# Sparse attention: scores issued two steps at a time, at every even step

## The chip, the cores and the metric

The kernel runs on all 8 cores of one Trainium2 chip. Each core handles two of the 16 sequences on its own; the cores exchange nothing. The metric is the device time of the slowest core in microseconds: for the kernel before it is 2505.06 us, the median of 3 runs (2501.62 to 2506.35). All profile rows below are of core 0, the slowest core of the profiled execution.

## The reference

One decoder layer: two token mixers (sparse attention and differential attention) on the same input, merged by gates, then a SwiGLU FFN, each followed by a layer norm. The change is in the sparse attention, which has three branches for each query:

```
o_cmp, probs = compressed_attention(q_nsa, k_cmp, v_cmp)      # 127 compressed blocks
idx   = select_blocks(probs, S)                               # top 8 of 32 blocks
o_slc = selected_attention(q_rot, k_s, v_s, idx)              # causal, selected blocks only
o_win = window_attention(q_rot, k_w, v_w)                     # the last 512 positions
y_a   = gates[0] * o_cmp + gates[1] * o_slc + gates[2] * o_win
```

There are 8 heads of 64 dimensions in 2 groups; a sequence has 2048 positions. Each branch is a softmax over its own keys: scores, exponential, mask, and the product with the values.

## The kernel before, in words

A core works through its two sequences one after the other, each in six stages: input projection (np), sparse attention (na), differential attention (da), merge (mg), output projection (wo) and FFN (ff). Each engine has its instructions written out by hand in its own list and runs it strictly in that order; semaphores (`wait_ge(*at(name, point))`, `then_inc(*tick(name, point))`) join them.

The sparse attention of one sequence is a list of 248 steps (`nsa_steps`). A step holds scores of one head and 512 queries, up to 1024 columns of keys x queries in two of the eight PSUM banks. The segments in it are of the compressed ("cmp"), the window ("win") or the selected ("sel") branch. For each step n:
- TensorE computes the scores into banks 2 * (n % 2) and the next one (`scores`, L959). It first waits until the exponential of step n - 2, which read the same banks, is done (`nexp`).
- ScalarE takes the exponential into `PT[n % 6]` (L1052); GpSimd masks it where needed (L1074 to L1082).
- TensorE multiplies by the values (`values`, L979 and L982), three steps later, into accumulators in banks 4, 5 and 6. VectorE closes an accumulator when its last step is done.

Scores of the window branch use 64 rows of the array (`KW`), those of the selected branch 96 (`KE`, with block masks in rows 64 to 95), those of the compressed branch 128.

Into these steps the projection for the *next* stage is filled (`fill`, L1013 and L1021): 56 tiles of eight 512-column matmuls each into bank 7, cut into pieces of 4 + 4, of 2 + 2 + 2 + 2, or of 2 + 1 + 2 + 1 + 2, one piece in a step. A piece that is not a tile's last stands behind the values of its step; a tile's last piece stands ahead of the scores of its step. ScalarE copies the finished tile out of bank 7 (`dp_copy`, L1246, L1253, L1255), and in its list this copy stands ahead of the exponential of the same step n:

```
if st["fill"] and st["fill"][2] == 8:
    dp_copy(s, st["fill"][0])
act.wait_ge(*at("nqk", (s, n)))
```

Steps 44 to 75, 116 to 127 and 240 to 247 hold no such piece.

Of the kernel before, what the change touches and what calls it, by code (L numbers as in the profile page):

```python
# [179 lines left out]
class Marks:  # L180
# [13 lines left out]
    def tick(self, name, point, by=1):  # L194
        sem, of = self.sem(name), SEM_OF.get(name, name)
        self.count[of] += by
        self.values[name, point] = self.count[of]
        return sem, by
# [4 lines left out]
    def at(self, name, point):  # L203
        return self.sem(name), self.known.get((name, point), 1)
# [175 lines left out]
def emit(nc, es, known):  # L380
# [22 lines left out]
    def pb(i):  # L403
        return ps[:, i, :]
# [534 lines left out]
    def pe_na(s):  # L939
        steps = nsa_steps(s)  # L940

        def scores(n):
            st = steps[n]
            if st["unit_starts"]:
                pe.wait_ge(*at("maskv", st["unit"]))
            if n >= 2:
                pe.wait_ge(*at("nexp", (s, n - 2)))
            for kind, g, Q, hh, kb, c0, c1, off, mask, opens, closes in st["segs"]:
                bank = 2 * (n % 2) + off // 512
                h = g * 4 + hh  # L950
                if kind == "cmp":
                    left, right = (kcmpH if h % 2 else kcmpL)[g][:, :], QU[h // 2][:, Q * 512:Q * 512 + 512]
                elif kind == "win":
                    left = KW[g][0:64, kb * 128:(kb + 1) * 128]
                    right = Tq[h][0:64, Q * 512 + c0:Q * 512 + c1]
                else:
                    left = KE[g][0:96, kb * 128:(kb + 1) * 128]
                    right = Tq[h][0:96, Q * 512 + c0:Q * 512 + c1]
                mm = pe.matmul(pb(bank)[:, off % 512:off % 512 + c1 - c0], lhsT=left, rhs=right, start=True,  # L959
                               stop=True)  # L960
            mm.then_inc(*tick("nqk", (s, n)))

        def values(n):
            st = steps[n]
            if st["masked"]:
                pe.wait_ge(*at("nmask", (s, n)))
            else:
                pe.wait_ge(*at("nexp", (s, n)))
            for kind, g, Q, hh, kb, c0, c1, off, mask, opens, closes in st["segs"]:
                k1 = (s, g, Q, hh)  # L970
                if kind == "cmp":
                    sixth("cev", k1)
                elif opens and k1 != (s, 0, 0, 0):
                    pe.wait_ge(*at({"win": "wev", "sel": "sev"}[kind], head_before(k1)))
                for c in range(c0, c1, 128):
                    qb = c // 128
                    p_ = PT[n % NPT][:, off + c - c0:off + c - c0 + 128]
                    if kind == "cmp":
                        mm = pe.matmul(pb(6)[:, 97 * qb:97 * qb + 97], lhsT=p_, rhs=VC[g][:, 0:97], start=True, stop=True)  # L979
                    else:  # L980
                        acc, v0 = (5, 2) if kind == "win" else (4, 0)
                        mm = pe.matmul(pb(acc)[:, 65 * qb:65 * qb + 65], lhsT=p_, rhs=VSW[:, kb, v0 + g, 0:65],  # L982
                                       start=opens and c == c0, stop=closes and c + 128 == c1, skip_group_check=True)
            mm.then_inc(*tick("npv", (s, n)))
# [9 lines left out]
        def turns(st):  # L994
            if st["selT"] is not None:
                u = st["selT"]
                pe.wait_ge(*at("nsel", u))
                sixth("maskv", u)
                for i in range(4):
                    mm = pe.transpose(out=pbf(6)[0:32, 512 + i * 128:512 + (i + 1) * 128], in_=nsel[:, i * 32:(i + 1) * 32],  # L1000
                                      identity=ident[:])
                mm.then_inc(*tick("selT", u))

        def fill(st):

            m, k0, k1 = st["fill"]
            if k0 == 0 and m > 0:
                pe.wait_ge(*at("dun_a", (s, m - 1)))
            if m < NTT:
                if m == 0:  # L1010
                    pe.wait_ge(*at("wdv", s))
                for k in range(k0, k1):
                    mm = pe.matmul(pb(7), lhsT=xT[:, k, m * 128:(m + 1) * 128], rhs=wdv[:, k, :], start=k == 0,  # L1013
                                   stop=k == 7)
            else:
                u, tg = DP_TILES[m - NTT]
                i = DP_LOADS.index(u) % 3
                if k0 == 0 and tg == 0:
                    pe.wait_ge(*at(f"dwbuf{i}", (s, u)))
                for k in range(k0, k1):  # L1020
                    mm = pe.matmul(pb(7), lhsT=dwbuf[i][:, k, :], rhs=xT[:, k, tg * 512:(tg + 1) * 512], start=k == 0,  # L1021
                                   stop=k == 7)
            if k1 == 8:
                mm.then_inc(*tick("dproj", (s, m)))
# [3 lines left out]
        for n in range(len(steps) + 3):  # L1028
            st = steps[n] if n < len(steps) else {"fill": None}
            if st["fill"] and st["fill"][2] == 8:  # L1030
                fill(st)
            if n < len(steps):
                scores(n)
            if n >= 3:
                turns(steps[n - 3])
                values(n - 3)
            if st["fill"] and st["fill"][2] < 8:
                fill(st)
# [820 lines left out]
    def pe_program():  # L1859
        pe.wait_ge(*at("id", 2))  # L1860
        for s in range(NSEQ):
            pe_np(s)
            pe_na(s)
            pe_da(s)
            pe_mg(s)
            pe_wo(s)
            pe_ff(s)
# [73 lines left out]
```

## Time and profile before

| | |
|---|---|
| runs, median (lowest to highest) | 2505.06 us (2501.62 to 2506.35) |
| profiled execution, its own time | 2502.77 us |
| span of core 0 in it | 2501.2 us |
| spans of the eight cores | 2493.1 to 2501.2 us |
| mean granted TensorE clock, core 0 | 0.987 |
| TensorE, ScalarE, VectorE, GpSimd busy | 95%, 46%, 50%, 30% |

Busy shares are means over the whole span; a stretch of its own shows what limits it. A matmul's recorded time includes its way through the array, so two matmuls that follow each other overlap in the record: what a matmul costs in a row of many is the distance from its start to the next one's. The same holds for ScalarE's instructions, whose records overlap by up to 0.1 us.

### The profile page before, as it was taken

The page shows a single profiled execution, that of the slowest core. Times are in us where ns is not written, and L with a number is a line of the kernel's source. Part 1 is how long each engine was busy: PE and PEld are TensorE (multiplying, and loading weights), DVE is VectorE, ACT ScalarE, POOL GpSimd, SP SyncE. Part 2 cuts the span into 40 slices and gives each one's busy share as a digit, 9 for nine tenths or more (in the row PEclk, how much of TensorE's full clock was granted, in tenths as well). Part 3 has the DMA queues.
Part 4 walks back from the last instruction along what each step waited for, and adds up shares of the span by engine and source line. Part 5 has one row for each costly group of instructions (what it writes and reads, how often), then busy time and mean ns, then how long its engine had stood idle before and what let it go on. Part 6 is the DMA issues. An engine that isn't in the chain of part 4 may idle for free.

```text
span 2501.2 us, 47501 instructions; the slowest of 8 cores (2493.1 to 2501.2 us)
## 1 busy us (share of the span) xinstructions
PE 2365.3 (95%) x15904; PEld 1174.7 (47%) x15904; DVE 1244.6 (50%) x2676; ACT 1145.5 (46%) x1497; POOL 759.7 (30%) x1445
## 2 busy tenths in 40 slices
PE   6988999999999999999989998999999999999997
PEld 3544445555444344444435444555554444444443
DVE  4846553465687212211775665525566961122137
ACT  4268789878223210011424787888861241101112
POOL 2034443343125200010750444433331351001027
PEclk9999999999999999999999999999999999999999
DMA  9410221511525721051983002124124346202402
GB/s 226 75 18 10 35 31 21 94 27 23 125 35 123 135 42 18 9 88 18 254 168 66 8 13 44 27 44 73 25 37 112 66 110 97 43 1 40 74 18 118
DMA packets 155563, 161.98 MB, mean 65 GB/s; under 512 B 100928, under 2 KB 106560, under 8 KB 154816
## 3 DMA queue, kind: packets, MB, share of 16 engines
q0 software_dynamic: 51328, 74.30, 19.9%
q1 hardware_dynamic: 104000, 84.64, 13.2%
q8 instruction: 136, 2.23, 0.4%
q14 instruction: 99, 0.81, 0.1%
HBM read 191.76 MB, written 16.78 MB: 83 GB/s over the span
## 4 chain that ended last, share of the span: by engine, by line
PE 81%; DVE 6%; ACT 5%; issue 4%; DMA 3%; POOL 1%; DVEq 0%; ACTq 0%; POOLq 0%; SPq 0%
PE ps L1750 12%; PE ps L1725 12%; PE ps L1730 12%; PE ps L589 8%; PE ps L959 8%; PE ps L1021 5%; PE ps L1288 4%; PE ps L1303 3%; PE ps L982 3%; PE ps L1631 3%; ACT PT L1052 3%; PE ps L1270 2%; PE ps L1013 2%; PE ps L1497 2%; PE ps L1489 2%
## 5 line engine op out<-in xcount | busy, mean ns | idle before, releaser
L1052 ACT ACTIVATE PT<-ps 128x1024 bf16<-128x1024 f32 (+2 forms) x496 | 442.2, 935 | 66.1 <-PE ps L959 57.2
L1761 ACT ACTIVATE sgt<-ps 128x512 bf16<-128x512 f32 x176 | 105.2, 598 | 650.5 <-PE ps L1725 650.5
L1782 DVE TENSOR_TENSOR AT<-ps,sgt 128x512 bf16<-128x512 f32 x176 | 121.7, 691 | 458.0 <-PE ps L1730 453.9
L1725 PE MATMUL ps<-h1T,wgub 128*128 128x512 bf16 x1408 | 336.6, 382 | 12.3 <-DMA h1T<-hbf 9.1
L1730 PE MATMUL ps<-h1T,wgub 128*128 128x512 bf16 x1408 | 333.6, 380 | 0.0
L1750 PE MATMUL ps<-WDN,AT 128*128 128x512 bf16 x1408 | 304.5, 379 | 0.0
L1333 ACT ACTIVATE DT<-ps 128x1024 bf16<-128x1024 f32 (+1 forms) x288 | 267.1, 977 | 70.2 <-PE ps L1270 70.1
L1078 POOL TENSOR_SCALAR_AFFINE_SELECT PT<-PT 128x128 bf16<-128x128 bf16 x512 | 153.3, 322 | 285.2 <-ACT PT L1052 282.5
L1725 PEld LDWEIGHTS ps<-h1T,wgub 128*128 128x128 bf16 x1408 | 138.1, 98 | 182.0 <-issue 18.9
L1730 PEld LDWEIGHTS ps<-h1T,wgub 128*128 128x128 bf16 x1408 | 138.0, 98 | 167.8 <-issue 3.5
L1750 PEld LDWEIGHTS ps<-WDN,AT 128*128 128x128 bf16 x1408 | 137.8, 98 | 166.1
L1704 POOL DMA_DIRECT2D wgub<-wgu x44 | 31.9, 726 | 587.5 <-PE ps L1730 587.5
L982 PEld LDWEIGHTS ps<-VSW,PT 128*128 128x128 bf16 x3296 | 150.1, 98 | 98.6 <-issue 47.4
L982 PE MATMUL ps<-VSW,PT 128*128 128x65 bf16 x3296 | 174.4, 195 | 15.1 <-POOL PT L1082 5.8
L959 PE MATMUL ps<-Tq,KE 96*128 96x512 bf16 (+3 forms) x640 | 175.7, 356 | 10.8 <-ACT PT L1052 7.5
L1021 PE MATMUL ps<-xT,dwbuf 128*128 128x512 bf16 x640 | 175.9, 381 | 0.2
L1288 PE MATMUL ps<-VD,DT 128*128 128x129 bf16 x2176 | 166.3, 220 | 9.5 <-DVE ac L1402 6.2
L1288 PEld LDWEIGHTS ps<-VD,DT 128*128 128x128 bf16 x2176 | 132.3, 98 | 71.4 <-issue 43.7
L589 PE MATMUL ps<-xT,wbuf 128*128 128x512 bf16 x640 | 144.7, 386 | 17.1 <-DMA wbuf<-wn 11.0
L1303 PE MATMUL ps<-xT,mwbuf 128*128 128x512 bf16 x512 | 135.3, 379 | 5.7 <-ACT gth L1340 5.7
L589 PE MATMUL ps<-xT,mwbuf 128*128 128x512 bf16 x512 | 115.7, 379 | 0.4 <-issue 0.4
L1631 PE MATMUL ps<-WO,MT 128*128 128x512 bf16 x512 | 115.1, 379 | 0.0
(183 smaller groups left out, 3099.5 us busy)
## 6 DMA issues: line engine op xcount, KB each, us to landing
wgub<-wgu POOLq DMA_DIRECT2D x44, 512.0 KB, 6.1
z2acc<-x SPq DMA_DIRECT2D x32, 512.0 KB, 8.4
out<-z2acc SPq DMA_DIRECT2D x32, 512.0 KB, 2.9
mwbuf<-wgm POOLq DMA_DIRECT2D x48, 256.0 KB, 4.5
WDN<-wdn POOLq DMA_DIRECT2D x44, 256.0 KB, 14.5
xs<-x SPq DMA_DIRECT2D x16, 512.0 KB, 20.8
xf<-x SPq DMA_DIRECT2D x16, 512.0 KB, 5.2
wbuf<-wn POOLq DMA_DIRECT2D x20, 256.0 KB, 9.1
```

Source lines behind the costliest of these rows:

```text
L589: mm = pe.matmul(pb(bank)[0:width, :], lhsT=w[:, k, :], rhs=xT[:, k, tg * 512:(tg + 1) * 512], start=k == 0, stop=k == 7)
L959: mm = pe.matmul(pb(bank)[:, off % 512:off % 512 + c1 - c0], lhsT=left, rhs=right, start=True, stop=True)
L982: mm = pe.matmul(pb(acc)[:, 65 * qb:65 * qb + 65], lhsT=p_, rhs=VSW[:, kb, v0 + g, 0:65], start=opens and c == c0, stop=closes and c + 128 ...
L1021: mm = pe.matmul(pb(7), lhsT=dwbuf[i][:, k, :], rhs=xT[:, k, tg * 512:(tg + 1) * 512], start=k == 0, stop=k == 7)
L1052: act.activation(out=PT[n % NPT][:, 0:w], in_=ps[:, b:b + 2, :].rearrange("p b q -> p (b q)")[:, 0:w], func=AF.Exp, scale=0.125).then_inc( ...
L1288: mm = pe.matmul(pb(4 + i // 3)[:, i % 3 * 129:i % 3 * 129 + 129], lhsT=DT[n % NDT][:, p0:p0 + 128], rhs=VD[:, kb, st["H"], 0:129], start= ...
L1303: mm = pe.matmul(pb(7), lhsT=mwbuf[t % 4][:, k, :], rhs=xT[:, k, tg * 512:(tg + 1) * 512], start=k == 0, stop=k == 7)
L1333: act.activation(out=DT[n % NDT][:].rearrange("p (c q) -> p c q", c=2)[:, :, 0:w], in_=ps[:, b:b + 2, 0:w], func=AF.Exp, scale=0.125).then ...
L1631: mm = pe.matmul(pb(b + hf), lhsT=MT[:, kc, tt * 128:(tt + 1) * 128], rhs=WO[:, kc, hf * 512:(hf + 1) * 512], start=kc == 0, stop=kc == 7)
L1725: mm = pe.matmul(pb(b), lhsT=wgub[j % 3][:, k, 0:128], rhs=h1T[:, k, cs], start=k == 0, stop=k == 7)
L1730: mm = pe.matmul(pb(b + 1), lhsT=wgub[j % 3][:, k, 128:256], rhs=h1T[:, k, cs], start=k == 0, stop=k == 7)
L1750: mm = pe.matmul(pb(b + hf), lhsT=AT[:, jj, tt * 128:(tt + 1) * 128], rhs=WDN[:, jj, hf * 512:(hf + 1) * 512], start=jj == 0, stop=jj == 10)
```

## The change

In the loop of TensorE's list for the sparse attention the scores of steps n and n + 1 are issued together at every even n. At an odd n no scores are issued. All other calls in the loop keep their place, and the lists of ScalarE, VectorE, GpSimd and SyncE are the same as before. The waits inside `scores` are the same too: those of step n + 1 still wait for the exponential of step n - 1.

```diff
@@ -1029,8 +1029,10 @@
             st = steps[n] if n < len(steps) else {"fill": None}
             if st["fill"] and st["fill"][2] == 8:
                 fill(st)
-            if n < len(steps):
+            if n < len(steps) and n % 2 == 0:
                 scores(n)
+                if n + 1 < len(steps):
+                    scores(n + 1)
             if n >= 3:
                 turns(steps[n - 3])
                 values(n - 3)
```

TensorE's list before, around step 211 (first sequence, second group, head 4, the last 512 queries), begins with the scores of step 210. L959 are scores, L982 values of the step whose PT buffer is named (PT3 is step 207, PT4 step 208, and so on), L1021 pieces of the projection; x4 are a piece of step 210 and the last piece, of step 211.

```order
L959 MATMUL ps<-Tq4_88,KW1_95 128x512
L959 MATMUL ps<-Tq4_88,KE1_94 128x512
L982 MATMUL ps<-VSW_96,PT3_144 128x65 x6
L1021 MATMUL ps<-xT_54,dwbuf2_167 128x512 x4
L959 MATMUL ps<-Tq4_88,KE1_94 128x512 x2
L982 MATMUL ps<-VSW_96,PT4_145 128x65 x8
L959 MATMUL ps<-Tq4_88,KE1_94 128x512 x2
L982 MATMUL ps<-VSW_96,PT5_146 128x65 x8
L1021 MATMUL ps<-xT_54,dwbuf2_167 128x512 x2
L959 MATMUL ps<-Tq4_88,KE1_94 128x512 x2
```

The same place of TensorE's list in the changed kernel, from the scores of step 210 to those of steps 212 and 213:

```order
L959 MATMUL ps<-Tq4_88,KW1_95 128x512
L959 MATMUL ps<-Tq4_88,KE1_94 128x512 x3
L982 MATMUL ps<-VSW_96,PT3_144 128x65 x6
L1021 MATMUL ps<-xT_54,dwbuf2_167 128x512 x4
L982 MATMUL ps<-VSW_96,PT4_145 128x65 x8
L959 MATMUL ps<-Tq4_88,KE1_94 128x512 x4
```

The scores of step 211 have moved from behind the tile's end to ahead of it, and those of step 213 stand directly behind those of step 212. Between the tile's end and the scores of step 213 there stood a pair of scores, values, a pair of scores, values and a piece; now there stand values and one pair of scores.

The second place is one where a tile is cut into 4 + 4, at steps 139 to 141 (same group, third and fourth head, first 512 queries). TensorE's list before, from the scores of step 139 to the first of step 141:

```order
L1021 MATMUL ps<-xT_54,dwbuf0_165 128x512 x8
L959 MATMUL ps<-Tq6_90,KW1_95 128x256
L959 MATMUL ps<-Tq6_90,KE1_94 128x256
L959 MATMUL ps<-Tq6_90,KE1_94 128x384
L959 MATMUL ps<-Tq6_90,KE1_94 128x128
L982 MATMUL ps<-VSW_96,PT4_145 128x65 x4
L959 MATMUL ps<-Tq6_90,KE1_94 128x512
L982 MATMUL ps<-VSW_96,PT5_146 128x65 x8
L1021 MATMUL ps<-xT_54,dwbuf0_165 128x512 x8
L959 MATMUL ps<-Tq7_91,KW1_95 128x512
```

TensorE's list there in the changed kernel, from the tile that ends at step 139 to the one that ends at step 141:

```order
L1021 MATMUL ps<-xT_54,dwbuf0_165 128x512 x8
L982 MATMUL ps<-VSW_96,PT4_145 128x65 x4
L959 MATMUL ps<-Tq6_90,KE1_94 128x512
L959 MATMUL ps<-Tq7_91,KW1_95 128x512
L959 MATMUL ps<-Tq7_91,KW1_95 128x384
L959 MATMUL ps<-Tq7_91,KW1_95 128x128
L982 MATMUL ps<-VSW_96,PT5_146 128x65 x8
L1021 MATMUL ps<-xT_54,dwbuf0_165 128x512 x8
```

The scores of step 141 (three window segments) have moved ahead of the tile that ends at that step; those of step 139 are gone from this piece, since they stand ahead of the first tile.

## Rows read from the trace of the kernel before

**Rows 1.** The page, core 0: span, and busy time by engine.
```profile
span 2501.2 us, 47501 instructions; the slowest of 8 cores (2493.1 to 2501.2 us)
...
PE 2365.3 (95%) x15904; PEld 1174.7 (47%) x15904; DVE 1244.6 (50%) x2676; ACT 1145.5 (46%) x1497; POOL 759.7 (30%) x1445
```

**Rows 2.** Stretches of the first sparse attention; columns as in the first row.
```profile
core 0: us, PE busy (x) PEld busy (x) DVE busy (x) ACT busy (x) POOL busy (x), PEclk, DMA share, GB/s
134.00:201.00 67.00, 63.48 (x519) 31.45 (x518) 36.09 (x138) 46.19 (x62) 30.19 (x91) 0.92 0.11 19
201.00:229.00 28.00, 23.16 (x285) 14.06 (x281) 15.74 (x61) 25.41 (x30) 12.61 (x40) 1.00 0.10 11
...
317.00:432.00 115.00, 113.57 (x1132) 59.02 (x1132) 48.10 (x171) 99.10 (x117) 43.40 (x144) 0.97 0.17 25
```

**Rows 3.** Waits, 134 to 443 us: total us, times, longest.
```profile
ACT VD L1246 <- PE ps L1013: 11.5, 13, 2.4
...
PE ps L959 <- ACT PT L1052: 6.1, 22, 0.5
...
PE ps L1000 <- DVE ysum L1125: 2.8, 1, 2.8
...
PE ps L982 <- DVE rg L1108: 0.4, 1, 0.4
```

**Rows 4.** ScalarE by line and shape, 134 to 443 us: busy us, mean ns.
```profile
L1052 ACT ACTIVATE PT<-ps 128x1024 bf16<-128x1024 f32 x184 | 182.9, 1024 | 30.7 <-PE ps L959 26.7 <-PE ps L1000 2.0 <-PE ps L982 0.2
L1052 ACT ACTIVATE PT<-ps 128x512 bf16<-128x512 f32 x40 | 23.4, 598 | 2.9 <-PE ps L959 2.7 <-PE ps L982 0.2
L1052 ACT ACTIVATE PT<-ps 128x768 bf16<-128x768 f32 x24 | 19.6, 815 | 1.4 <-PE ps L959 1.4
```

**Rows 5.** Timeline of TensorE around step 211: start us, us.
```profile
398.41 1.02 PE L1021 MATMUL ps<-xT,dwbuf 128*128 128x512 bf16 x4
399.27 0.60 PE L959 MATMUL ps<-Tq,KE 96*128 96x512 bf16 x2
399.70 0.41 PE L982 MATMUL ps<-VSW,PT 128*128 128x65 bf16 x8
399.94 0.60 PE L959 MATMUL ps<-Tq,KE 96*128 96x512 bf16 x2
...
401.19 0.59 PE L959 MATMUL ps<-Tq,KE 96*128 96x512 bf16 x2
```

**Rows 6.** Timeline of ScalarE, same place.
```profile
399.52 0.59 ACT L1255 CAST QD<-ps 128x512 bf16<-128x512 f32 x1
400.02 1.02 ACT L1052 ACTIVATE PT<-ps 128x1024 bf16<-128x1024 f32 x1
```

**Rows 7.** Timeline of TensorE, a tile cut into 4 + 4 (ends at step 141).
```profile
309.35 1.89 PE L1021 MATMUL ps<-xT,dwbuf 128*128 128x512 bf16 x8
```

**Rows 8.** Timeline of ScalarE, same place.
```profile
311.33 0.59 ACT L1255 CAST KD<-ps 128x512 bf16<-128x512 f32 x1 [0.74 <-PE ps L1021]
311.93 1.02 ACT L1052 ACTIVATE PT<-ps 128x1024 bf16<-128x1024 f32 x1
```

**Rows 9.** Timeline of TensorE, window scores of step 209.
```profile
395.83 0.59 PE L1021 MATMUL ps<-xT,dwbuf 128*128 128x512 bf16 x2
396.36 0.61 PE L959 MATMUL ps<-Tq,KW 64*128 64x256 bf16 x4
396.90 0.42 PE L982 MATMUL ps<-VSW,PT 128*128 128x65 bf16 x8
```

**Rows 10.** Stretches with their granted clock (columns as in rows 2).
```profile
170.00:175.00 5.00, 4.64 (x16) 1.44 (x15) 3.36 (x11) 1.61 (x2) 0.29 (x1) 0.50 0.01 3
210.00:220.00 10.00, 8.10 (x98) 5.04 (x99) 4.86 (x19) 9.01 (x11) 4.64 (x14) 1.00 0.00 1
```

**Rows 11.** Timeline of TensorE at 172 us, four projection matmuls.
```profile
172.35 1.90 PE L1013 MATMUL ps<-wdv,xT 128*128 128x512 bf16 x4
```

**Rows 12.** Timeline of ScalarE in steps 242 to 246, without projection work.
```profile
435.72 4.85 ACT L1052 ACTIVATE PT<-ps 128x1024 bf16<-128x1024 f32 x5
```

## The prediction

> **What bounds the kernel now.** I read the page's first part first: TensorE is busy for 95% of the span, VectorE for 50%, ScalarE for 46% [rows 1]. The change touches only the sparse attention, which core 0 runs from 134 to 443 us (first sequence) and from 1367 to 1672 us (second), so I then cut the first of these into stretches [rows 2]. The stretch without projection work, 201 to 229 us, is ScalarE's: it is busy 25.41 of 28 us, TensorE 23.16. The others are TensorE's: 63.48 of 67 us and 113.57 of 115 us, with ScalarE at 69% and 86%. There is little slack on either side: TensorE waits for an exponential for only 6.1 us in the whole window [rows 3].
>
> I write S(n), V(n), F(n) for the scores, values and projection piece of step n, E(n) for ScalarE's exponential, and C for the copy that ScalarE makes of a finished projection tile. ScalarE's order is not changed: where F(n) ends a tile, C stands *before* E(n) in its queue. That is the fact on which this forecast rests. A wide E (1024 columns) takes 1.02 us, 768 columns 0.82, 512 columns 0.60 [rows 4]; C takes 0.59 [rows 6].
>
> **One tile end now.** The timeline at 398 to 401 us shows step 211, an end with a wide E [rows 5, 6]. The last four projection matmuls start at 398.41 and end at 399.43, C starts at 399.52 (0.09 later) and E(211) at 400.02, so it ends at 401.04; S(213), which needs its bank, starts at 401.19 (0.15 later). From the start of F(211), two matmuls (0.43) after 398.41, so at 398.84, this is 2.35 us. TensorE has meanwhile F(211), S(211), V(208), S(212), V(209), F(212). By starts a pair of 512-column matmuls is worth 0.43 us (399.27 to 399.70, 0.216 each) and eight value matmuls 0.24 (399.70 to 399.94), so this is 4 x 0.43 + 2 x 0.24 = 2.20 us. It covers the chain but for 0.15.
>
> **One tile end after the change.** S(211) is now issued together with S(210), ahead of F(210) and F(211). E(211) can't use that: it stands behind C, which still waits for the end of F(211). Between the start of F(211) and the wait of S(213), TensorE has left only F(211), V(208) and S(212): 0.43 + 0.24 + 0.43 = 1.10 us. The chain is as long as before, 2.35. So TensorE stands for 1.25 us instead of 0.15: **+1.10 us**. Behind the waiting S(213) stand V(209), F(212), V(210), F(213), all ready; nothing else is left to run. The next pair holds no end, and its S find their exponentials done: from S(213) to S(215) TensorE has S, V, F, V, F, S, again 4 x 0.43 + 2 x 0.24 = 2.20 us, and E(213) is done 0.60 + 0.15 + 1.02 + 0.15 = 1.92 us after S(213) starts. No second stall, and nothing that gives the first back.
>
> **How many.** There are 56 ends in a sequence. 52 lie on odd steps, 4 on even ones (steps 80, 90, 100 and 110). By the step tables of the code:
> - Tile ends with a two-matmul last piece on odd steps, wide E: 28 x 1.10 = 30.8 us.
> - The same with 768 columns (5): E is 0.20 shorter, the stall 1.05 less the at most 0.05 of today: 5 x 1.0 = 5.0. With 512 columns (1): 0.8.
> - Ends with a four-matmul last piece (steps below 20, and 128 to 143), 9 with a wide E. The eight matmuls of a tile start at 309.35 and end at 311.24, 0.16 more than 8 x 0.216; C starts at 311.33 and E at 311.93, when its scores are ready [rows 7, 8]. Once the scores are there beforehand, E starts with C's end, 0.50 after C's start [rows 6]. From the start of the last piece (half of the tile, 0.86 us): 0.86 + 0.16 + 0.09 + 0.50 + 1.02 + 0.15 = 2.78 us, against TensorE's 0.86 + V + S, some 1.35 us, since a neighbour step is often a narrow one. Stall 1.4, none now: 12.6 us. With 512 columns (9): E 0.42 shorter, 0.9 us: 8.1.
> - The even ends: the order C, E is now covered by two S, two V and a piece (1.77 against 1.92), but the next S of the pair waits for one more E. I put 0.45 us on each: 1.8.
> Sum 59.1 us for a sequence.
>
> **What comes off.** (1) A score of the window branch uses 64 rows of the array, everything around it 96 or 128. This costs time [rows 9]: two projection matmuls at 395.83 should be followed at 396.26, the 64-row scores start at 396.36; they are 512 columns in all (0.43), yet the values follow at 396.90, 0.54 later. So each way costs 0.1 us. In 16 pairs of a sequence two such scores now touch, which saves two switches: 16 x 0.2 = 3.2 us, of which some falls inside a stall; I take 2.5. The Trainium skill ("TensorEngine Tiling (Array Packing)", Key Properties) says that changing the tiling mode drains TensorE; taken alone, that rule makes this change a gain of 6.4 us over both sequences. The trace agrees with a cost, 0.1 us a switch. (2) Four times in the kernel TensorE waits for VectorE's selection of blocks, 2.8 us in one case of the first sequence [rows 3]. VectorE's part starts before the last one or two ends ahead of it, so these stalls fall into a wait that is there already: 2 us each, 4 us a sequence. (3) The other waits of V, for masks and for closed accumulators, are partly filled: 1 us. (4) Against this, in the 52 steps without projection work: after S(n+1) TensorE runs V and V, 0.91 us with the scores, and a new S is due every 0.97 us (five E in 4.85 us [rows 12]); a switch or a narrow E makes TensorE late by about 0.1. I add 1 us. Net 59.1 - 2.5 - 4 - 1 + 1 = 52.6 us a sequence, **105 us** for two.
>
> Everything behind the attention (differential attention, merge, FFN) keeps its order, and the DMA queues and VectorE, GpSimd and SyncE run the same lists with more time. I cost them at nothing; were they to lose, the wait would show there in the trace. The profiled execution took 2502.8 us (span 2501.2), the median of the runs is 2505.1. 2502.8 + 105 = 2608; the runs lie up to 2 us higher, so 2609.
>
> **Bounds.** The trace has no row of TensorE stopped in this way, so the stall itself is bounded: if a third is absorbed in today's waits the sum is 75 us (2580); if TensorE also loses 0.25 us at each of the 112 ends by late weight loads and restarts it is 133 us (2638).
>
> **The clock.** At 170 to 175 us the granted clock is 0.50, so at the 1.2 GHz level, after TensorE had waited for VectorE; at 210 to 220 us TensorE is busy 81% in many short pieces and the clock is 1.00, the 2.4 GHz level [rows 10]. After the change the work of four steps, 4 x 0.43 + 4 x 0.24 + 4 x 0.43 = 4.40 us, lies in 5.65 us, 78%: I take the clock as kept. In the four-piece stretches it is nearer 70%, which no row shows steadily.
>
> **The rivals.**
> - *Stalls mostly absorbed.* TensorE's waits in the window are of nine kinds, from 6.1 down to 0.4 us, 21 us together [rows 3]. If the stalls fill all of these in both sequences, 118 - 42 = 76 us are left (2579); with ScalarE's own idle time before its copies used too, some 50 (2553). Against it: most waits are in places without tile ends.
> - *The clock falls.* At the lower level four matmuls take 1.90 us, as long as eight at the upper [rows 7, 11]. If it falls in the four-piece stretches, 36 pairs with some 2.8 us of work each, and part of the stall is filled by it, some 2.2 us a pair come on top: 2690. The Trainium skill ("TensorE: Matmul & The Clock Gate", A second HAM failure mode: psum-queue depth-cycling) tells of a kernel whose short idles between groups made the clock swing between its levels; rows 10 speak against it here at 81%.
> - *Faster.* If ScalarE's copy did not hold E back, only the saved switches would be left: 32 pairs x 0.2 = 6.4 us, and the 12 us of TensorE's waits for exponentials that earlier scores might remove: 2487 to 2499. It decides as soon as the extra stall at an end is under 0.06 us. Against it stands the queue order C before E.
> - *No change* would need the stalls to be as large as these gains.
>
> **Chances.** The forecast 0.88; stalls mostly absorbed 0.05; the clock 0.03; faster 0.02; no change 0.02. A difference of 0.2% (5 us) is about what a measurement can tell here. So slower 0.96, same 0.02, faster 0.02. The range 2575 to 2640 holds the forecast's own bounds; the rivals are left out.
>
> **What would show it.** In the changed kernel's trace TensorE's waits for ScalarE before the scores (L959) should grow from 6 us to some 55 in the window, about 50 of them near 1.2 us; ScalarE's idle time before its copies (11.5 us before L1246 now [rows 3]) should grow too, by about 0.4 us a copy; the attention should end near 495 us instead of 443, and the rest of the kernel keep its length. The steps without projection work should keep their 0.97 us. I am wrong if E(n) runs before C, if the pair after an end recovers the stall, or if the clock falls.

## The result, and the profile after

The changed kernel takes 2589.88 us (median of 4 runs, 2586.46 to 2593.49), against 2505.06 us for the kernel before: a ratio of 1.0342 with a 95% interval of 1.0319 to 1.0364. It is slower by 85 us; 105 were forecast (2609, range 2575 to 2640). All figures here are of runs in which no die ran slow; with one slow run counted in, the kernel before has a median of 2505.7, from which the 84 us of the expectations below come.

The page of the changed kernel, core 5 (its slowest), answers to [rows 1]:

```profile
span 2586.8 us, 47501 instructions; the slowest of 8 cores (2577.0 to 2586.8 us)
...
PE 2366.4 (91%) x15904; PEld 1175.0 (45%) x15904; DVE 1242.8 (48%) x2676; ACT 1139.9 (44%) x1497; POOL 751.7 (29%) x1445
```

Every engine's instruction count is that of before, and so is its busy time but for 8 us at most (GpSimd); TensorE's share fell from 95% to 91%. No work was added, so the 85 us are waiting. The list of waits in the changed kernel, 134 to 490 us (total us, times, longest), says who waits; it answers to [rows 3]:

```profile
PE ps L959 <- ACT PT L1054: 57.9, 74, 1.4
...
ACT VD L1248 <- PE ps L1013: 25.8, 16, 3.9
```

TensorE's wait for an exponential ahead of the scores grew from 6.1 to 57.9 us in this sequence, and ScalarE's wait ahead of its copy of a projection tile from 11.5 to 25.8. Each waits for the other in turn. (ScalarE's lines are numbered two higher now, L1054 for L1052.)

The timeline of TensorE at step 211 of the changed kernel (start us, us), the place of [rows 5]:

```profile
435.64 0.82 PE L959 MATMUL ps<-Tq,KE 96*128 96x512 bf16 x3
436.30 0.34 PE L982 MATMUL ps<-VSW,PT 128*128 128x65 bf16 x6
436.48 1.02 PE L1021 MATMUL ps<-xT,dwbuf 128*128 128x512 bf16 x4
437.34 0.41 PE L982 MATMUL ps<-VSW,PT 128*128 128x65 bf16 x8
437.58 0.60 PE L959 MATMUL ps<-Tq,KE 96*128 96x512 bf16 x2
439.25 0.59 PE L959 MATMUL ps<-Tq,KE 96*128 96x512 bf16 x2 [1.07 <-ACT PT L1054]
...
442.14 1.03 PE L1021 MATMUL ps<-xT,dwbuf 128*128 128x512 bf16 x4
```

and that of ScalarE there, the place of [rows 6]:

```profile
436.18 1.02 ACT L1054 ACTIVATE PT<-ps 128x1024 bf16<-128x1024 f32 x1 [1.07 <-PE ps L959]
437.60 0.59 ACT L1257 CAST QD<-ps 128x512 bf16<-128x512 f32 x1 [0.39 <-PE ps L1021]
438.08 2.94 ACT L1054 ACTIVATE PT<-ps 128x1024 bf16<-128x1024 f32 x3
```

Read them together. S(211) is in the first row (the last two of its three matmuls) and ends at 436.46. ScalarE is still in E(210) then, until 437.20. E(211) could start there, but the copy stands ahead of it, and ScalarE sits idle for 0.39 us, until the tile has ended at 437.50. So E(211) starts at 438.08 only, and S(213) at 439.25. The last piece F(211) starts two matmuls (0.43) after 436.48, at 436.91; to S(213) that is 2.34 us, where the forecast has 2.35. From 437.58 on TensorE has 0.43 us of scores, then nothing: by starts it stands 1.24 us (the 1.07 in brackets counts from the recorded end of the scores, 0.17 later). The four projection matmuls at 442.14 are the same place one tile on, 5.66 us after those at 436.48; the forecast has 5.65.

The table below gives where the time went. It is the time from the start of one step's exponential to that of another, first sequence, median over the eight cores. The stall of an end shows two steps on, so that of a stretch's last end falls into the next stretch. (Medians of parts do not add up exactly; the whole attention took 305.5 us before and 348.8 after in the first sequence, 301.2 and 344.4 in the second.)

| steps | what lies in them | before | after |
|---|---|---|---|
| 0 to 20 | 10 ends, four-matmul pieces | 30.4 | 40.8 |
| 20 to 24 | a block selection, 1 end | 11.3 | 7.5 |
| 24 to 44 | 5 ends, two-matmul pieces | 22.8 | 27.9 |
| 44 to 76 | no projection work | 30.9 | 31.7 |
| 76 to 80 | no end | 5.4 | 5.4 |
| 80 to 96 | 2 even and 2 odd ends | 17.5 | 19.1 |
| 96 to 116 | 2 even and 2 odd ends | 24.0 | 25.8 |
| 116 to 128 | no projection work | 14.8 | 13.4 |
| 128 to 144 | 8 ends, four-matmul pieces | 24.3 | 31.7 |
| 144 to 148 | a block selection, 1 end | 10.2 | 7.8 |
| 148 to 176 | 7 ends, two-matmul pieces | 32.7 | 39.2 |
| 176 to 208 | 8 ends, the same | 36.7 | 44.7 |
| 208 to 240 | 8 ends, the same | 38.0 | 45.6 |
| 240 to 247 | no projection work | 6.7 | 6.7 |

What follows the attention did not change: 924.4 us before and 923.2 after between the two attentions, 831.3 and 831.2 behind the second (medians over the cores).

### The profile page after: what moved, and what is told of

It reads as the page before. It is cut to its first block, busy times and chain, and to the rows that moved or that the text cites. A ratio compares the mean times of both kernels' runs of the same rounds, so it can differ in the third digit from the quotient of the medians.

```text
span 2586.8 us, 47501 instructions; the slowest of 8 cores (2577.0 to 2586.8 us)
## 1 busy us (share of the span) xinstructions
PE 2366.4 (91%) x15904; PEld 1175.0 (45%) x15904; DVE 1242.8 (48%) x2676; ACT 1139.9 (44%) x1497; POOL 751.7 (29%) x1445
## 4 chain that ended last, share of the span: by engine, by line
PE 77%; ACT 8%; DVE 7%; issue 5%; DMA 2%; POOL 0%; DVEq 0%; ACTq 0%; POOLq 0%; SPq 0%
PE ps L1752 12%; PE ps L1727 11%; PE ps L1732 11%; PE ps L589 8%; PE ps L959 6%; ACT PT L1054 6%; PE ps L1021 5%; PE ps L1290 4%; PE ps L1305 3%; PE ps L982 3%; PE ps L1633 3%; PE ps L1272 2%; PE ps L1013 2%; PE ps L1499 2%; PE ps L1491 2%
## 5 line engine op out<-in xcount | busy, mean ns | idle before, releaser
L1054 ACT ACTIVATE PT<-ps 128x1024 bf16<-128x1024 f32 (+2 forms) x496 | 440.4, 937 | 92.2 <-PE ps L959 90.9
L1727 PE MATMUL ps<-h1T,wgub 128*128 128x512 bf16 x1408 | 335.6, 382 | 11.9 <-DMA h1T<-hbf 9.3
L959 PE MATMUL ps<-Tq,KE 96*128 96x512 bf16 (+3 forms) x640 | 166.8, 358 | 56.7 <-ACT PT L1054 54.9
L982 PEld LDWEIGHTS ps<-VSW,PT 128*128 128x128 bf16 x3296 | 148.7, 99 | 81.7 <-issue 23.0
L1021 PE MATMUL ps<-xT,dwbuf 128*128 128x512 bf16 x640 | 174.5, 379 | 0.0
L982 PE MATMUL ps<-VSW,PT 128*128 128x65 bf16 x3296 | 167.1, 196 | 4.1 <-DVE ytmp L1175 1.8
L589 PE MATMUL ps<-xT,wbuf 128*128 128x512 bf16 x640 | 146.0, 388 | 14.8 <-DVE Rr L644 8.6
L959 PE MATMUL ps<-Tq,KW 64*128 64x512 bf16 x448 | 90.2, 304 | 42.7 <-ACT PT L1054 37.7
```

What stands on the lines that cost most here:

```text
L589: mm = pe.matmul(pb(bank)[0:width, :], lhsT=w[:, k, :], rhs=xT[:, k, tg * 512:(tg + 1) * 512], start=k == 0, stop=k == 7)
L1054: act.activation(out=PT[n % NPT][:, 0:w], in_=ps[:, b:b + 2, :].rearrange("p b q -> p (b q)")[:, 0:w], func=AF.Exp, scale=0.125).then_inc( ...
L1727: mm = pe.matmul(pb(b), lhsT=wgub[j % 3][:, k, 0:128], rhs=h1T[:, k, cs], start=k == 0, stop=k == 7)
```

## The experiments

Two theories. A: the copy stands ahead of E(n) in ScalarE's list, so a tile's end holds E(n) back, and what TensorE has left to do until it needs E(n) decides how long it stands. B: issuing the scores in pairs is itself the cost, whatever ScalarE's order.

**e1, the copy behind the exponential**

```diff
         for n, st in enumerate(steps):
             b, w = 2 * (n % 2), st["width"]
-            if st["fill"] and st["fill"][2] == 8:
-                dp_copy(s, st["fill"][0])
             act.wait_ge(*at("nqk", (s, n)))
...
                            scale=0.125).then_inc(*tick("nexp", (s, n)))
+            if st["fill"] and st["fill"][2] == 8:
+                dp_copy(s, st["fill"][0])
```

> The changed kernel (scores in pairs at every even step), with one more edit: in ScalarE's list the copy of a finished projection tile stands behind the exponential of its step, not ahead of it. Theory A (the copy ahead of E(n) ties the exponential to the end of the tile, and that is the stall): with the scores of step n there early, E(n) can run before the tile ends, at S(n+2) TensorE waits some 0.2 us instead of 1.25, and the next tile's first piece finds bank 7 free (the copy ends about 1.64 us after the last piece starts, the piece is issued at 1.97). The time falls by nearly all of the 84 us, to 2485 to 2505 us; TensorE's waits for exponentials before L959 fall from 57.9 us to under 15 us. Rival B (issuing scores in pairs is itself the cost: a single pair of score banks filled in a lump leaves ScalarE without work): the time stays at 2575 to 2595 us, whatever the order of the copy.

Measured: ratio to the kernel before 1.0055 (1.0040 to 1.0070), so 71 of the 85 us are gone. The stretches with odd ends alone are within 0.6 us of their times before: 30.5, 22.8, 24.0, 32.7, 37.3 and 37.8 us (steps 0 to 20, 24 to 44, 128 to 144, 148 to 176, 176 to 208, 208 to 240). The wait list of e1, 134 to 480 us:

```profile
PE ps L959 <- ACT PT L1052: 8.3, 23, 0.6
...
PE ps L1021 <- ACT draw L1255: 3.7, 4, 1.2
```

The timeline of ScalarE in e1, steps 210 to 213, shows the mended queue:

```profile
406.25 1.94 ACT L1052 ACTIVATE PT<-ps 128x1024 bf16<-128x1024 f32 x2 [0.59 <-PE ps L959]
408.07 0.59 ACT L1257 CAST QD<-ps 128x512 bf16<-128x512 f32 x1
408.54 1.97 ACT L1052 ACTIVATE PT<-ps 128x1024 bf16<-128x1024 f32 x2
```

E(210) and E(211) run in one go, and the copy comes after them. A holds: the pairs are all there and the stall is not. But the time missed the expected 2505 by 12 us, and the second wait row says where a part of it lies: at the *even* ends of steps 80 to 116, where the scores stand behind the tile, a late copy makes the next tile wait for its bank. Steps 80 to 96 took 20.2 us there (17.5 before), 96 to 116 took 27.9 (24.0). And steps 44 to 76, with no copy at all, took 33.3 us instead of 30.9.

**e2, the same edit in the kernel before** (the diff of e1's ScalarE list, with TensorE's list unchanged).

> The kernel before (scores one step at a time), with only ScalarE's order changed: the copy of a finished tile behind the exponential of its step. Theory A: here the scores of step n stand behind the tile's end, so E(n) can't start earlier, and the copy now waits for it; the next tile's first piece waits for the copy, some 1.0 us at each of 56 ends (less where E is narrow). I expect 2580 to 2610 us: neither the order of the scores nor that of the copy is good or bad alone. Rival B (the copy's place ahead of E costs by itself, in both kernels): this one gets faster than 2505 us.

Measured: 1.0355 (1.0333 to 1.0376), 2590.7 us, inside the expected range. TensorE at the end of step 211's tile in e2:

```profile
443.11 0.59 PE L1021 MATMUL ps<-xT,dwbuf 128*128 128x512 bf16 x2 [0.88 <-ACT QD L1255]
```

The next tile's first piece waits for the copy, which waits for an exponential whose scores stand behind the tile. So the rival named in this expectation, that the early copy costs by itself in both kernels, falls. Each order of ScalarE's list fits one order of TensorE's: copy first with scores behind the end, copy last with scores ahead of it.

**e3 and e4, the two halves of the change.** A function `paired(n)` says where n and n + 1 go together (shown against the changed kernel):

```diff
+        def paired(n):
+            end = steps[n + 1]["fill"] is not None and steps[n + 1]["fill"][2] == 8
+            return not end          # e3; e4 returns end
...
-            if n < len(steps) and n % 2 == 0:
+            if n < len(steps) and (n % 2 == 0 or not paired(n - 1)):
                 scores(n)
-                if n + 1 < len(steps):
+                if n % 2 == 0 and paired(n):
                     scores(n + 1)
```

> Scores in pairs at even steps, but not where step n+1 ends a projection tile: there (52 of 124 pairs a sequence) one step at a time as before. Theory A: no stall is added. What is left is the saved switching of 64-row scores, 11 pairs of the 16, 0.2 us each in two sequences = 4.4 us off, and 0.75 us a sequence lost in the steps without projection work: 2500 to 2506 us. The gain of 3 to 4 us at the two block selections of a sequence should be gone too. Rival B (pairs as such cost): 72 of 124 pairs are left, so some 49 of the 84 us: 2550 us.

> Scores in pairs only where step n+1 ends a projection tile (52 pairs a sequence), one step at a time elsewhere. Theory A: the whole loss is here, 2580 to 2600 us, and the time between the scores of step 20 and those of step 24 still shrinks from 11.3 us to about 7.5, if the stalls ahead of it fill TensorE's wait for the block selection and keep the clock up. Rival B (pairs as such cost): 52 of 124 pairs, so some 35 of 84 us: 2540 us.

Measured: e3 1.0135 (1.0115 to 1.0156, two runs), 34 us; e4 1.0247 (1.0228 to 1.0265), 62 us. Neither theory as I had put it expected either: e3 took 2536.6 us, where A has 2500 to 2506 and B 2550, and e4 2565.6 us, where A has 2580 to 2600 and B 2540. Their wait lists (e3 first, then e4, 134 to 480 us):

```profile
PE ps L959 <- ACT PT L1058: 27.5, 60, 0.8
```

```profile
PE ps L959 <- ACT PT L1058: 34.7, 76, 1.5
```

In the four-piece stretches every odd step is an end, so TensorE's list there is that of before in e3 and that of the changed kernel in e4, and the times follow: 30.5 and 24.3 us, and 40.9 and 31.7. In the two-piece stretches both cost, 36.1 and 35.7 us for steps 148 to 176 against 32.7 before and 39.2 after. What I had missed is the pair *behind* an end. With S(211) back behind the tile, S(213) still stands directly behind S(212), so TensorE has F, S, V, S = 3 x 0.43 + 0.24 = 1.53 us against the chain's 2.35, not 2.20. In e4 S(213) is behind V and F again, but S(211) is gone from the cover: 2 x 0.24 + 3 x 0.43 = 1.77 us. So the four kernels are four doses of one thing. Over the 23 ends of steps 148 to 240:

| kernel | work until S(n+2) | added stall by rows | measured for an end |
|---|---|---|---|
| before | 2.20 us | 0 | 0 |
| e4 | 1.77 | 0.43 | 0.52 |
| e3 | 1.53 | 0.67 | 0.56 |
| after | 1.10 | 1.10 | 0.96 |

The last column is the growth of the three stretches divided by 23 (11.9, 12.8 and 22.1 us). The order is as the rule says, but the steps are not even: e3 cost 0.11 less than by rows and e4 0.09 more, and the two are close to each other. Why was not tried apart. The sharper form of A was made from these two runs; e5 tests it.

**e5, the pairs at odd steps**

```diff
+        def together(n):
+            return n % 2 == 1 and n + 1 < len(steps) and not steps[n + 1]["unit_starts"]
...
-            if n < len(steps) and n % 2 == 0:
+            if n < len(steps) and not together(n - 1):
                 scores(n)
-                if n + 1 < len(steps):
+                if together(n):
                     scores(n + 1)
```

> The scores in pairs at every odd step n (n and n+1 together; step 0 and the steps that start a unit with selected blocks alone), ScalarE's order as before. So the scores of a step that ends a tile stand behind the tile again. Theory A in its sharper form (an end costs by what TensorE still has to do between the tile's last piece and the scores that need E(n), against 2.35 us of copy and exponential): 2.20 us of work are back ahead of S(n+2), but S(n+3) now stands directly behind S(n+2) and needs E(n+1), done 0.5 us later. So half a stall at the 34 ends with a two-matmul piece in a sequence, about +0.5 each, and none in the four-piece stretches, which keep 30.4 and 24.3 us as in the kernel before: 2520 to 2540 us. Rival B (pairs as such cost 0.35 us each): 2575 to 2595 us, and the four-piece stretches are longer too.

Measured: 1.0131 (1.0108 to 1.0154), 2538.7 us, so 33 us against the expected 15 to 35. 117 pairs a sequence against the changed kernel's 124, at two fifths of the loss: B falls. Steps 128 to 144 took 24.1 us, as before. Steps 0 to 20 took 27.5 us in the first sequence (30.4 before) and 29.7 in the second (28.5 before), longer there, against the expectation. A part of both differences is the clock: in the second sequence of the kernel before four cores with a granted clock of 1.00 took 27.8 us, four with 0.96 or 0.97 took 29.2 to 29.4, and in e5 seven cores kept 1.00 in the first sequence and three in the second. The two-piece ends cost 0.35 us each over steps 148 to 240 (8.0 us for 23), less than the 0.5 expected. TensorE's waits in e5, 134 to 450 us:

```profile
PE ps L959 <- ACT PT L1057: 22.9, 49, 1.5
```

**e6 and e7, each end with the order that fits it** (e7 with the loop of e3)

```diff
+            if st["fill"] and st["fill"][2] == 8 and n % 2 == 0:
+                dp_copy(s, st["fill"][0])            # ahead of the exponential
...
+            if st["fill"] and st["fill"][2] == 8 and n % 2 == 1:
+                dp_copy(s, st["fill"][0])            # behind it
...
+        def paired(n):                               # e7 alone
+            return steps[n]["fill"] is not None
```

> The changed kernel with the copy behind the exponential only where a tile ends at an odd step (scores issued early); at the four even ends of a sequence, where the scores stand behind the tile, the copy stays ahead. In e1 the stretch of steps 80 to 116 took 6.5 us longer than in the kernel before, and TensorE waited there for the copy before L1021. Theory A: these 6 us a sequence go, 2500 to 2508 us; the stretch of steps 44 to 76 without projection work stays 0.7 to 2.4 us longer. If instead the late copy itself is the cost there (ScalarE near its limit), the stretch 80 to 116 keeps more than 3 of the 6.5 us: 2508 to 2517 us.

> As e6, and one step at a time in the 52 steps without projection work. Theory A with the clock: the stretch of steps 44 to 76 goes back to 30.7 to 30.9 us with the granted clock at 1.00; the whole lies 1.5 to 5 us below e6, at 2497 to 2505 us, near the kernel before. If the longer stretch 44 to 76 comes from late copies ahead of it and not from the pairs in it, nothing is gained against e6.

Measured: e6 1.0025 (1.0012 to 1.0038), 2509.7 us, and e7 1.0023 (1.0011 to 1.0035), 2507.3 us, both some 2 us above the range that A gave them; the stretches tell more. In e6 steps 96 to 116 fell from 27.9 to 24.1 us, the kernel before's time, and 80 to 96 from 20.2 to 18.9: 5.1 of e1's 6.6 us excess are gone, so the late copy at even ends was most of it (1.5 us are left, where the other reading wanted over 3). The other excess, steps 44 to 76, is for its larger part the clock. First the changed kernel on core 5, its columns as in [rows 2]:

```profile
212.00:230.00 18.00, 14.04 (x176) 8.24 (x176) 10.00 (x34) 16.17 (x19) 9.37 (x31) 1.00 0.04 9
230.00:236.00 6.00, 4.60 (x58) 2.52 (x56) 2.67 (x11) 5.42 (x7) 1.74 (x6) 1.00 0.01 3
236.00:244.00 8.00, 7.52 (x57) 3.98 (x57) 4.77 (x21) 5.77 (x7) 2.77 (x9) 0.57 0.09 18
```

the same stretch on its core 0:

```profile
236.00:244.00 8.00, 6.66 (x81) 3.63 (x78) 5.59 (x24) 7.09 (x9) 3.42 (x11) 1.00 0.09 18
```

then e7, with one step at a time there:

```profile
197.00:229.00 32.00, 26.79 (x323) 16.02 (x322) 19.22 (x74) 29.30 (x34) 15.25 (x50) 1.00 0.05 11
```

With pairs TensorE on core 5 was busy 78% and 77% of the two first windows, in lumps with waits of 0.2 to 0.6 us between them (one of 0.86 at the start), and then the granted clock fell to 0.57, mostly the 1.2 GHz level, for 8 us. Only some cores lose it. In the changed kernel five of eight kept a clock of 1.00 and took 31.7 us in the first sequence; the three where it fell took 33.4, 33.4 and 34.6 (31.5 against 33.4, 33.4 and 34.4 in the second). So the pairs themselves cost 0.8 us here and a fallen clock 1.7 to 2.9 more. In e1 and e6 it fell in 13 of 16 cases (eight cores, two sequences), in e8 below in 14. In the six kernels with single steps there, e7 and the kernel before among them, it fell in none of 96, and e7 took 30.9 and 30.7 us, exactly as before. What decides whether it falls where there are pairs is not shown. The Trainium skill ("TensorE: Matmul & The Clock Gate", A second HAM failure mode: psum-queue depth-cycling) tells of frequent short idles between groups of matmuls that make the clock swing; here the trace agrees on the cores where it fell. Yet e7 as a whole gained next to nothing on e6. Steps 116 to 128 hold no projection work either, and there single steps took 15.2 us, pairs 13.3.

**e8, pairs only in the steps without projection work** (`paired(n)` returns `steps[n]["fill"] is None`, ScalarE as before).

> Scores in pairs only in the 52 steps without projection work, one at a time elsewhere, ScalarE's order as before. Theory A: no tile ends there, so no stall; the stretch of steps 44 to 76 grows by 0.7 us if the clock holds and by 2.4 us where it falls: 2503 to 2508 us. Rival B (pairs as such): 26 of 124 pairs, 18 of 84 us, so 2520 us.

Measured: 1.0022 (0.9999 to 1.0044), not to be told from no change. The parts can be told: steps 44 to 76 took 33.3 us (+2.4, of which 1.7 where the clock fell), steps 116 to 128 took 12.7 us (14.8 before). B's 18 us are excluded. The gain at 116 to 128 begins in GpSimd's list. Its timeline in the kernel before:

```profile
280.05 0.80 POOL L1078 TENSOR_SCALAR_AFFINE_SELECT PT<-PT 128x128 bf16<-128x128 bf16 x3 [0.17 <-ACT PT L1052]
280.79 2.15 POOL L1232 DMA_DIRECT2D mwbuf<-wgm  x4
282.90 0.57 POOL L1240 DMA_DIRECT2D dwbuf<-wd  x1
283.44 0.34 POOL L1078 TENSOR_SCALAR_AFFINE_SELECT PT<-PT 128x128 bf16<-128x128 bf16 x1
283.69 1.05 POOL L1082 TENSOR_SCALAR_AFFINE_SELECT PT<-PT 128x128 bf16<-128x128 bf16 x4
```

GpSimd issues five weight loads, 2.7 us, ahead of the mask of step 119. V(119) waits for that mask until 284.65. One step at a time, S(123) stands behind V(119) and starts at 285.01, though its banks have been free since 282.85, the end of E(121), and ScalarE runs dry. V(119), S(123) and E(123) in the timeline of the kernel before, then a window with its granted clock:

```profile
284.65 0.55 PE L982 MATMUL ps<-VSW,PT 128*128 128x65 bf16 x8 [1.98 <-POOL PT L1082]
285.01 1.04 PE L959 MATMUL ps<-Tq,KE 96*128 96x512 bf16 x2
286.21 1.02 ACT L1052 ACTIVATE PT<-ps 128x1024 bf16<-128x1024 f32 x1 [2.36 <-PE ps L959]
282.00:289.00 7.00, 4.94 (x42) 2.80 (x43) 1.73 (x6) 4.27 (x5) 2.75 (x8) 0.76 0.97 143
```

After the wait of 1.98 us two scores take 1.04 us instead of the 0.59 or 0.60 of [rows 5]: the clock has fallen too. In pairs S(123) goes out with S(122), ahead of V(119).

**e9 and e10, the useful part alone.** e9 is the kernel before with `paired(n)` returning `116 <= n < 128`; e10 has `116 <= n < 144` and the late copy at steps 128 to 143.

> The kernel before with scores in pairs at steps 116 to 127 only. In e8 this stretch took 12.7 us against 14.8 and 14.3 in the kernel before, since the scores of step 123 no longer stand behind the values of step 119, whose mask GpSimd gives only after issuing five weight loads (2.7 us). Theory: 2.0 + 1.6 us off, at 2499 to 2503 us (0.14% off, a ratio of about 0.9986), with the rest of the attention as before. Rival: the next stretch gives it back, since VectorE's accumulators or the block selection set it; then the steps 144 to 148 grow by as much, and the ratio is 1.000.

> As e9, and pairs with the copy behind the exponential at steps 128 to 143 as well. In e6 and e7 the stretch of steps 128 to 144 took 24.04 us against 24.29 before. Theory: 0.5 us less than e9 over both sequences, not to be told apart in the time, but in the stretch: 24.0 us. If the block selection behind it (steps 144 to 148) is set by VectorE, that 0.25 us comes back there.

Measured: e9 0.9996 (0.9971 to 1.0020), e10 0.9985 (0.9972 to 0.9998). In the stretches e9 took 12.7 and 13.8 us for steps 116 to 128 (14.8 and 14.3 before) and e10 24.0 us for 128 to 144 (24.3 before) in both sequences, and steps 144 to 148 did not give it back (8.7 against 10.2 us in the first, 8.4 and 8.6 against 8.4 in the second). The second sequence missed the 1.6 us that I expected of it, 0.5 came, and the clock says why. In the kernel before it fell in steps 116 to 128 on every core, in both sequences (means 0.77 or 0.88). In e9 it kept 1.00 on all eight cores in the first sequence (12.7 us each) and on one in the second; the seven others had 0.88 and 13.8 us, against 14.2 to 14.5 before at the same 0.88. So the order of TensorE's list is worth about 0.5 us and a fall avoided 1.1; whether it is avoided changed from one sequence to the other. The gains are there in the trace, some 2.5 us in e9, but in the time only e10's interval lies below 1, and barely. e10 is the best of these kernels, by 0.15% at the most likely, in effect the kernel before.

## Why the prediction was right, and where its sizes missed

- **The bound and the mechanism.** The chain F end, copy, E(n), S(n+2) was put at 2.35 us and is 2.34; the period of four steps at an end was put at 5.65 us and is 5.66. e1 shows the copy's place as the cause: with it moved, the pairs stay and 71 of 85 us go. The wait list has 57.9 us before L959, 55 were forecast; but they are 74 waits of 0.2 to 1.4 us and not some 50 near 1.2. ScalarE's idle time before its copies grew by 0.6 us a copy (22.6 to 57.9 us over 56), not by 0.4. The attention ended at 486 us instead of near 495.
- **Two-matmul ends.** For the 28 of them in steps 24 to 44 and 148 to 240 (23 wide, 4 of 768 columns, 1 of 512) the forecast has some 30 us less the saved switches, 29; measured 5.1 + 6.5 + 8.0 + 7.6 = 27.2. TensorE's wait after a wide one is 1.03 us in the mean by its record, so 1.20 by starts, against 1.25. Held. Those of 768 columns were over-sized: 0.68, so 0.85 by starts, against 1.05.
- **Four-matmul ends: each stall held, the stretches came out shorter.** 11.5 us were forecast for steps 0 to 20 and 9.2 for 128 to 144; measured 10.4 and 7.4 (9.4 and 7.4 in the second sequence). The stalls themselves are as forecast. TensorE's waits for E(139), a wide one, and for E(143), of 512 columns:

```profile
333.53 0.59 PE L959 MATMUL ps<-Tq,KW 64*128 64x512 bf16 x3 [1.41 <-ACT PT L1054]
341.61 0.59 PE L959 MATMUL ps<-Tq,KW 64*128 64x256 bf16 x4 [0.66 <-ACT PT L1054]
```

  Over the nine wide ends the mean is 1.20 us by the record, over the nine narrow ones 0.71; with 0.17 for the way from record to starts these are 1.4 and 0.9, the forecast's own figures. What is missing is in part that the last end's stall, S(21) and S(145) waiting, lies behind each stretch (0.8 us each); the rest, up to 1 us in a stretch, was not traced.
- **The ends of steps 80 to 116, over-sized.** Four odd ends and four even ones were put at 6.1 us; the two stretches grew by 3.3. The waits for exponentials are there: 0.92, 0.81, 1.12 and 1.12 us by the record after the odd ends, and 0.32 or 0.33 for the second scores after each even one, so 0.5 by starts where the forecast has 0.45. But the fourth odd one, end 115, has its stall behind E(116). And three waits of V for masks and accumulators, 2.7 us together before, fell to 1.2: term (3), put at 1 us for everything, was too small.
- **Block selections, under-sized.** Term (2) was 2 us each. Steps 20 to 24 shrank by 3.7 us although the stall of end 19 (0.8 by starts) lies in them, so what came off is 4.5. Two things add up. The stalls ahead fill TensorE's waits for VectorE, which fell from 3.2 to 1.1 us: these are the 2 us that I counted. And the clock no longer falls behind them, which I had not counted. The row at 170 to 175 us [rows 10] had 0.50; in the changed kernel the granted clock behind that place is

```profile
176.00:184.00 8.00, 6.20 (x58) 2.90 (x56) 5.86 (x21) 4.67 (x7) 2.59 (x10) 1.00 0.01 2
```

  That this comes from the stalls and not from the pairs is shown by e2, which has stalls and no pairs (7.7 us for steps 20 to 24), and by e3, which has pairs and no stalls there (11.3). What the clock is worth is shown by single cores: in e2 and e4 (8.3 us in the median, where I expected 7.5) those that kept 1.00 took 7.5 to 7.7 us, those where it fell to means of 0.70 to 0.82 took 8.7 to 9.4.
- **Steps without projection work.** Forecast +1 us, measured +0.8 at 44 to 76 and -1.4 at 116 to 128, although the stall of end 115 lies in the latter. I had not looked at which instruction S(123) stood behind; this was a gain that rows of the trace before would have shown.
- **"Nothing gives the first back."** True within the four steps. But the reasoning on the next pair (2.20 us against 1.92) looked only at its second scores after an early S(213). It did not show me that a pair behind an *unchanged* end loses too; that came out of e3, which took 31 us more than the upper end of its expectation for this reason.
- **The rivals.** The clock did fall, but not in the four-piece stretches where I placed the rival: steps 134 to 201 us have a granted clock of 0.95, higher than the 0.92 of [rows 2] (two of the eight cores had 0.89 in steps 0 to 20 and took 42.8 us instead of 40.8). It fell in the stretch without projection work, on three of eight cores, and a fall was among the signs of being wrong that I had named. But the price there is 1.7 to 2.9 us a sequence, not the 40 of the rival. The faster case is excluded by the stall itself, 1.24 us at step 211. And e1, without that stall, does not show the 6.4 us of the saved switches, term (1): steps 208 to 240, with 4 of the 16 pairs, took 37.8 us there against 38.0, and steps 128 to 144, with none of them, 24.0 against 24.3. Whether a wait that is left at each end hides them was not tried apart.

In all, 105 us were forecast and 85 measured; by the table a sequence grew by 41.7 us where the forecast has 52.6. The ends cost some 5 us less than forecast after terms (1) and (3), the block selections took off 4 more, and the steps without projection work cost 1.6 less. What the clock did at the block selections was in no term.

## What to carry to other kernels

Moving work ahead on one engine helps only if the engine that consumes it can get at it: look at what stands ahead of the consumer in its own in-order list, here a copy that waits for a tile that the change left where it was. Price such a move by the work that the producer has left between the blocked chain's start and the next wait on it, against the chain's length; the difference is the stall, and both numbers can be read off one timeline. And where a list is run in order, two orders may have to be changed together: either alone cost 3.4% and 3.6%, both together 0.55%, and 0.25% with the old order of the copy kept at the even ends (e6). No order tried made the kernel clearly faster than before.

## What the runs showed of the hardware

- The granted clock fell to 0.57 on a core where, from 213 to 236 us, no wait of TensorE was over 0.6 us by its timeline, while it stayed at 1.00 through stalls of 1.2 us at every fourth step, with TensorE busy 33.33 of 40 us:

```profile
430.00:470.00 40.00, 33.33 (x346) 17.95 (x345) 7.57 (x26) 30.42 (x35) 9.55 (x36) 1.00 0.08 15
```

- The same instructions in the same order (steps 44 to 76 of the changed kernel, first sequence) kept the clock on five cores and lost it on three; 31.7 us became 33.4 to 34.6. With single steps there, it was lost in none of 96 cases.
- A stall can pay for part of itself: where TensorE would have waited 2.8 us for VectorE in one piece and then run at half clock, stalls of 0.8 to 1.1 us ahead of it left the clock at its upper level on all eight cores of the changed kernel, and the place took 7.5 us instead of 11.3.
- Issuing five weight loads occupies GpSimd for 2.7 us. A mask queued behind them held up TensorE for 1.98 us and, through it, ScalarE for 2.36, and TensorE's next scores ran at the lower clock.
